# The drive matrices on VectorE in three passes, angles from short tables, and another order of the own-token stage

**Profile.** The page is one execution under the profiler, slowest core; times in us unless marked ns, Lnnn a source line. Parts: engine busy times, 40 slices in busy tenths (PEclk is TensorE's granted clock), DMA queues, the critical chain, the costliest instruction groups (busy, mean ns, idle before and its releaser), DMA issues. The chain is left out here.

```text
span 479.8 us, 5949 instructions; the slowest of 8 cores (471.7 to 479.8 us)
## 1 busy us (share of the span) xinstructions
PE 422.6 (88%) x2111; PEld 292.9 (61%) x2112; DVE 363.8 (76%) x573; ACT 236.9 (49%) x412; POOL 156.1 (33%) x158
## 2 busy tenths in 40 slices
PE   2989899897999999889869998589998996499994
PEld 1668577676888878767634474356586574244441
DVE  3815999799645789886988899699486689989542
ACT  4537855559556542423433350636134289587221
POOL 0003216322234343276649995460000033300000
PEclk9999999999899999999998999599995799799999
DMA  8896647284757512021022953017152304900051
GB/s 223 259 333 194 215 142 272 96 286 159 236 181 259 193 69 89 0 99 78 0 87 76 123 146 109 1 20 84 63 154 44 66 1 119 356 8 2 7 191 65
DMA packets 29573, 61.28 MB, mean 128 GB/s; under 512 B 14728, under 2 KB 16552, under 8 KB 28136
## 3 DMA queue, kind: packets, MB, share of 16 engines
q1 hardware_dynamic: 29544, 60.90, 43.4%
HBM read 55.12 MB, written 4.59 MB: 124 GB/s over the span
## 5 line engine op out<-in xcount | busy, mean ns | idle before, releaser
L923 PE MATMUL all_acc<-past_w_hi,past_x_hi 128*128 128x512 f32 x176 | 73.0, 415 | 11.4 <-DVE past_w_lo L776 9.2
L580 DVE TENSOR_TENSOR past_x_lo<-all_weights,past_x_hi 128x1024 fp32r<-128x1024 f32 x32 | 41.3, 1292 | 44.7 <-ACT past_x_hi L445 44.4
L285 PE MATMUL all_acc<-all_weights 128*128 128x512 f16 x312 | 72.6, 391 | 0.0
L923 PE MATMUL all_acc<-past_w_hi,past_x_lo 128*128 128x512 f32 x176 | 69.5, 395 | 0.0
L923 PE MATMUL all_acc<-past_w_lo,past_x_hi 128*128 128x512 f32 x176 | 69.4, 394 | 0.0
L445 ACT CAST past_x_hi<-all_weights 128x1024 fp32r<-128x1024 f32 x32 | 33.4, 1044 | 49.6 <-PE all_acc L923 19.6
L285 PEld LDWEIGHTS all_acc<-all_weights 128*128 128x128 f16 x312 | 31.0, 102 | 37.5 <-issue 5.2
L248 ACT ACTIVATE all_weights<-all_weights,all_gain_scaled 128x256 f16<-128x256 f32 x48 | 22.4, 502 | 53.7 <-DVE all_top L236 33.2
L923 PEld LDWEIGHTS all_acc<-past_w_hi,past_x_hi 128*128 128x128 f32 x176 | 33.6, 191 | 20.4 <-DVE past_x_lo L580 11.0
L256 DVE SCALAR_TENSOR_TENSOR all_weights<-all_weights,all_gain_scaled 128x256 f16<-128x256 f32 x56 | 39.7, 749 | 7.6 <-ACT all_weights L248 7.2
L452 ACT ACTIVATE all_weights<-all_weights 128x1024 f32<-128x1024 f32 x32 | 33.7, 1053 | 12.7 <-DMA all_weights<-in_x_tok 12.6
(11 more groups left out here) (329 smaller groups left out, 871.2 us busy)
## 6 DMA issues: line engine op xcount, KB each, us to landing
all_weights<-in_x_t SPq DMA_DIRECT2D x32, 512.0 KB, 6.0
all_weights<-in_x_tok SPq DMA_DIRECT2D x32, 512.0 KB, 5.4
all_weights<-in_w SPq DMA_DIRECT2D x7, 1024.0 KB, 7.8
all_weights<-in_w_out SPq DMA_DIRECT2D x1, 2560.0 KB, 12.4
past_u<-in_w SPq DMA_DIRECT2D x4, 512.0 KB, 8.4
own_cos<-in_x_tok SPq DMA_DIRECT2D x4, 512.0 KB, 9.0
out<-own_sin SPq DMA_DIRECT2D x8, 256.0 KB, 2.1
all_weights<-in_w_out SPq DMA_DIRECT2D x1, 1536.0 KB, 7.6
```

The costliest lines, as they stand in the source:

```text
L285: last = nc.tensor.matmul(out, w[:, k, c0:c0 + P], x[:, k, :], start=m == 0, stop=m == last_step)
L580: nc.vector.tensor_tensor(x_lo[:, t % 3], raw[t % 3], x_hi[:, t % 3], SUB).then_inc(lo_ready, 1)
L923: last = nc.tensor.matmul(acc[t % 3], x[:, t % 3, k, :], w[:, k, :], start=m == 0, stop=m == len(steps) - 1)
```

**Old kernel.**

| what | value |
|---|---|
| median of 3 runs | 479.96 us |
| the profiled execution's own time | 481.57 us |
| its span, slowest core | 479.8 us (cores 471.7 to 479.8) |
| TensorE matmuls | 422.6 us busy, 88% |
| VectorE | 363.8 us, 76% |
| ScalarE | 236.9 us, 49% |
| GpSimd | 156.1 us, 33% |
| granted clock of TensorE, mean by core | 0.955 to 0.972 |
| 255 to 285 us: TensorE / VectorE / GpSimd busy | 30.0 / 27.0 / 28.4 us |
| 285 to 315 us: the same | 21.4 / 25.1 / 17.9 us |
| granted clock, 300 to 315 us | 0.66 |
| granted clock, 360 to 375 us | 0.56 |

**Task.**

```python
def reference(x, ...):
    z = rmsnorm(x, norm_g) @ w_in
    u, g_ssm, q, k, v, g_attn = split(z)
    # S5: per group, A and B discretised, s[t] = A s[t-1] + B u[t], y = Re(C s) + D u
    y_ssm = glu(gelu(s5(u))) * silu(g_ssm)
    # window 128 = own chunk + previous chunk, T5 bias, sinks
    y_attn = softmax_attention(q, k, v) * silu(g_attn)
    return rmsnorm(x + concat(y_ssm, y_attn) @ w_out, final_norm_g)
```

**Change tried.** Four things change in own_tokens, and one in the stage before it.

- The drive matrices: 24 products and sums of 512 columns on GpSimd become three passes of 4096 columns on VectorE.
- The angles: instead of 65 angles for each group made on GpSimd in four passes of 2080 columns, with VectorE rounding in between, GpSimd makes 16 (a coarse and a fine table of 8) and VectorE adds them in one broadcast pass of 2048, rounds and subtracts.
- The order: VectorE makes the drive matrices before piece 4 and the output powers after piece 5, and the taps are made after turn(2) instead of before turn_drive. ScalarE takes the sines ahead of move(7) and the first rows of piece 4 ahead of move(4). ScalarE again makes the high half of piece 6, which VectorE made alone.
- Load of piece 7 is issued ahead of the Toeplitz copies.
- Three rows of piece 2 (rows 5 to 7) move from the end of the stage before into own_tokens.

```diff
...
+        if p > 1:
+            pe.wait_ge(self.piece_scale, p - 1)
...
-                        self.piece_hi(act, 2, range(0, 3))
+                        self.piece_hi(act, 2, range(0, 2))
-                        self.piece_hi(act, 2, range(3, 6))
+                        self.piece_hi(act, 2, range(2, 5))
-                        self.piece_hi(act, 2, range(6, KT))
+                        self.piece_hi(act, 2, range(5, 7))
...
-                    for k in {9: range(0, 2), 11: range(2, 5), 13: range(5, KT)}.get(n, ()):
+                    for k in {9: range(0, 1), 11: range(1, 4), 13: range(4, 5)}.get(n, ()):
...
-                        pe.wait_ge(self.piece_scale, 1)
...
-            cos, sin = sb("cos", [P, GROUPS, STEPS + 1]), sb("sin", [P, GROUPS, STEPS + 1])
+            cos, sin = sb("cos", [P, GROUPS, STEPS]), sb("sin", [P, GROUPS, STEPS])
...
+            short, short_whole, short_lo = (self.gate_ssm[:, n, :].rearrange("p (g k) -> p g k", g=GROUPS) for n in range(3))
...
+                sp.wait_ge(proj_done, last_use(4) + 1)
+                self.load_piece(sp, 7)
+                sp.dma_start(mask[:, :], i["mask"]).then_inc(mask_loaded, 16)
-                sp.wait_ge(proj_done, last_use(4) + 1)
-                self.load_piece(sp, 7)
-                sp.dma_start(mask[:, :], i["mask"]).then_inc(mask_loaded, 16)
...
-                        pe.wait_ge(line_ready, 1)
+                        pe.wait_ge(in_moved, GROUPS // 4)
...
-                    pe.wait_ge(taps_moved, GROUPS // 4)
+                        pe.wait_ge(line_ready, 1)
...
+                        pe.wait_ge(taps_moved, GROUPS // 4)
...
                     project(n)
                 self.spread_energy(pe, 5, top_ps)
                 project(8)
-                for n in range(GROUPS // 4):
-                    tap(n)
+                project(9)
                 for n in range(GROUPS // 4):
                     turn_drive(n)
                 self.spread_energy(pe, 6, top_ps)
-                project(9)
+                project(10)
                 drive_quarter(0)
-                project(10)
                 drive_quarter(1)
                 turn(0)
                 project(11)
                 drive_quarter(2)
-                project(12)
                 turn(1)
                 turn(2)
-                outputs(0)
+                for n in range(GROUPS // 4):
+                    tap(n)
+                project(12)
                 drive_quarter(3)
                 turn(3)
                 turn(4)
+                outputs(0)
                 pe.wait_ge(moved, 12)
                 self.spread_energy(pe, 7, last_top_ps)
                 outputs(1)
...
+                    if q == 0:
+                        act.wait_ge(ca_ready, 1)
...
+                def sines():
+                    act.wait_ge(angle, 1)
+                    nc.scalar.activation(cos[:, :, :], sin[:, :, :], ACT.Sin, scale=math.pi).then_inc(half_sin, 1)
+                    act.wait_ge(half_sin, 1)
+                    nc.scalar.activation(cos[:, :, :], cos[:, :, :], ACT.Square)
+                    nc.scalar.activation(sin[:, :, :], sin[:, :, :], ACT.Sin, scale=6.2831845).then_inc(trig, 1)
+                def move_in(n):
+                    act.wait_ge(in_done, n + 1)
+                    nc.scalar.copy(w_in[:, 4 * n:4 * n + 4, :].rearrange("p g c -> p (g c)"), y_ps[:, n % 2, :]).then_inc(in_moved, 1)
+                self.piece_hi(act, 2, range(7, KT))
-                self.piece_hi(act, 4)
+                self.square_piece(act, 5)
+                self.piece_hi(act, 4, range(0, 4))
+                self.piece_hi(act, 4, range(4, KT))
-                self.square_piece(act, 5)
+                sines()
-                    act.wait_ge(in_done, n + 1)
-                    nc.scalar.copy(w_in[:, 4 * n:4 * n + 4, :].rearrange("p g c -> p (g c)"), y_ps[:, n % 2, :]).then_inc(in_moved, 1)
-                act.wait_ge(angle, 1)
-                nc.scalar.activation(cos[:, :, :], sin[:, :, :], ACT.Sin, scale=math.pi).then_inc(half_sin, 1)
-                act.wait_ge(half_sin, 1)
-                nc.scalar.activation(cos[:, :, :], cos[:, :, :], ACT.Square)
-                nc.scalar.activation(sin[:, :, :], sin[:, :, :], ACT.Sin, scale=6.2831845).then_inc(trig, 1)
+                    move_in(n)
+                self.piece_hi(act, 6)
+                move(10)
-                move(10)
...
-                def prepare_alone(p):
-                    self.scale_piece(v, p, top_ps)
-                    v.wait_ge(self.piece_scale, p)
-                    for k in range(KT):
-                        raw, hi, _ = self.piece(p)
-                        if k >= 2:
-                            v.wait_ge(self.w_lo_done, KT * p + k - 1)
-                        nc.vector.tensor_scalar(hi[:, k, :], raw[:, k, :], self.gain_scaled[:, p, k:k + 1], None,
-                                                MUL).then_inc(self.w_hi_done, 1)
-                        self.piece_lo_row(v, p, k)
-                def output_powers(between):
+                def drive_powers():
+                    g_in = w_in[:, :, :].rearrange("p g (j h) -> p g j h", h=GROUP)
+                    other = flat[:, 0:GROUPS * P].rearrange("p (g j h) -> p g j h", g=GROUPS, h=GROUP)
+                    full = [P, GROUPS, STEP, GROUP]
+                    b_re, b_im = (self.bb[:, n].unsqueeze(2).to_broadcast(full) for n in range(2))
+                    falling = pw[:, 0:STEP, :, :].rearrange("p l x g -> p x g l")[:, :, :, ::-1]
+                    re, im = (falling[:, x].unsqueeze(3).to_broadcast(full) for x in range(2))
+                    tt(g_in, b_re, re, MUL)
+                    tt(other, b_im, im, MUL)
+                    nc.vector.tensor_tensor(g_in, g_in, other, ADD).then_inc(g_ready, 1)
+                    v.wait_ge(g_ready, 1)
+                def output_powers():
-                    between()
...
-                def whole_turns(n):
-                    v.wait_ge(wound, n + 1)
-                    nc.vector.tensor_scalar(cos[:, :, :], sin[:, :, :], ROUND, ROUND, ADD, SUB).then_inc(whole_ready, 1)
-                    v.wait_ge(whole_ready, n + 1)
+                def angles():
+                    full = [P, GROUPS, STEP, STEP]
+                    v.wait_ge(wound, 1)
+                    tt(sin[:, :, :].rearrange("p g (a b) -> p g a b", b=STEP), short[:, :, 0:STEP].unsqueeze(3).to_broadcast(full),
+                       short[:, :, STEP:].unsqueeze(2).to_broadcast(full), ADD)
+                    ts(cos[:, :, :], sin[:, :, :], ROUND, ROUND, ADD, SUB)
+                    nc.vector.tensor_tensor(sin[:, :, :], sin[:, :, :], cos[:, :, :], SUB).then_inc(angle, 1)
...
                 c.link(nc.vector.memset(rho[:, :, 0:1], 0.0))
                 ts(glu_b, glu_b, 0.5, None, MUL, ALU.bypass)
                 ts(minus_sink[:, :], sink, -1.0, None, MUL, ALU.bypass)
+                for k in range(5, KT):
+                    self.piece_lo_row(v, 2, k)
                 prepare(3)
                 v.wait_ge(line_done, 1)
                 nc.vector.tensor_copy(line, y_ps[0:HEADS, 0, 0:LINE]).then_inc(line_ready, 1)
                 skips()
-                output_powers(lambda: prepare(4))
+                angles()
+                first_state()
+                drive_powers()
+                prepare(4)
+                prepare(5)
+                output_powers()
                 v.wait_ge(ca_ready, 1)
-                prepare(5)
-                whole_turns(0)
-                move_taps()
-                first_state()
-                whole_turns(1)
-                nc.vector.tensor_tensor(sin[:, :, :], sin[:, :, :], cos[:, :, :], SUB).then_inc(angle, 1)
-                prepare_alone(6)
+                prepare(6)
                 v.wait_ge(trig, 1)
                 nc.vector.tensor_scalar(cos[:, :, :], cos[:, :, :], -2.0, 1.0, MUL, ADD).then_inc(tables_ready, 1)
                 v.wait_ge(tables_ready, 1)
                 scan_quarter(0)
+                finish_state(1)
+                move_taps()
                 v.wait_ge(moved, 11)
                 measure_gate(slice(0, 2))
-                finish_state(1)
                 scan_quarter(2)
                 measure_gate(slice(2, 4))
                 finish_state(3)
...
-                g_in = w_in[:, :, :].rearrange("p g (j h) -> p g j h", h=GROUP)
-                def drive_powers(js):
-                    for j in js:
-                        l = STEP - 1 - j
-                        c.link(nc.gpsimd.tensor_tensor(g_in[:, :, j, :], self.bb[:, 0], over_h(self.pw[:, l, 0]), MUL))
-                        c.link(nc.gpsimd.tensor_tensor(tp, self.bb[:, 1], over_h(self.pw[:, l, 1]), MUL))
-                        if j < STEP - 1:
-                            c.link(nc.gpsimd.tensor_tensor(g_in[:, :, j, :], g_in[:, :, j, :], tp, ADD))
-                full = [P, GROUPS, STEPS + 1]
-                over_k = lambda x: x.unsqueeze(2).to_broadcast(full)
```

(26 more changed lines are left out.)

**After the run.** New time over old: 1.0634, so slower.

| | before | after |
|---|---|---|
| median, 6 executions each | 480.25 us | 510.9 us (509.94 to 511.76) |
| ratio | | 1.0634, 95% interval 1.0578 to 1.069 |
| the profiled execution's own time | 481.57 us | 509.94 us |
| spans of its cores | 471.7 to 479.8 us | 488.8 to 496.4 us (six cores), 507.6 and 508.1 us (cores 0 and 1) |

In a later measurement, beside the kernel before, the changed kernel took 508.56 us (median of 8); with all cores at the full clock it took 497.5 us (2 of the 8), and the ratio of those to the kernel before was 1.0367 (1.0305 to 1.0428).

What follows compares the result with a forecast made beforehand. VectorE was taken to set the pace between 251 and 365 us, nearly tied with TensorE in the changed stretch. finish_state(5) 9 to 10 us later, less 3.5 for the earlier start, gave 6 us more: 486 us, range 478 to 493.

Steps and rivals of the forecast that it cites:

- The stage starts about 3.5 us earlier: End of the earlier stage: three weight rows leave it, so own tokens start about 3.5 us earlier.
- VectorE gets 16 to 18 us back from GpSimd's silence: VectorE, pieces 3 and 4, output powers and skip addition: without GpSimd's 24 products, 16 to 18 us come back.
- Three passes at 4.4 us each: VectorE ahead of piece 4: three added passes of 4096, estimated at 4.4 us each, 13 us.
- TensorE stands 9 us at the halo projection and 8 to 10 us at projection 9: TensorE waits some 9 us for ScalarE's move behind piece 4's scale, then 8 to 10 us for move(7) behind the sines.
- The second sum: TensorE's pause at project(9), 8 to 10 us: three sine passes of 1.94 us and two table loads of 1.3 us.
- The first scan was then to begin no earlier after the stage's start: First scan in own_tokens: claimed to begin no earlier after the stage's start than before.
- finish_state(5) comes 9 to 10 us later: VectorE, third scanned quarter: 9 to 10 us later after the stage's start; less 3.5 that is 6 us.
- The sum: Between first and second scan: taps 7.32 us, with VectorE's copies about 9 us, where VectorE was idle 6.9 us.
- The rest is TensorE's queue and keeps the shift: From finish_state(5) on: what follows is TensorE's queue and keeps the 6 us shift.
- The two forecast pauses: TensorE's waits at the halo projection, some 9 us, and at project(9), 8 to 10 us.

**Why the prediction was wrong: the taps were moved, and what hangs on them was not counted.**

The forecast was 486 us with a range of 478 to 493; measured were 510.9 us, and 497.5 us where no core had the lower clock. The direction was right and the size was not. T is the start of the own-token stage. outputs(q) are the matmuls that give the outputs of quarter q, turn(n) those beside the scans, and finish_state(5) is VectorE's last step on the third scanned quarter, for which outputs(2) waits.

- The stage starts about 3.5 us earlier, with three weight rows fewer at the end of the one before. It started 3.7 us earlier (245.7 us against 249.4).
- VectorE gets 16 to 18 us back from GpSimd's silence. It got somewhat more: pieces 3 and 4, the output powers and the skip addition came down from 43.9 us to 24.0, by 19.9 us. In the Trainium skill, page "SBUF — State Buffer", section "SBUF: two separate sides", VectorE and GpSimd share a pair of ports that one of them holds alone for an instruction; a 4608-column addition of 8.31 us beside GpSimd's work and 4.96 us without it agrees with that.
- Three passes at 4.4 us each. They took 4.42. With only the drive matrices put back on GpSimd, the kernel took 496.7 us instead of 497.5: what VectorE then saves in passes it loses to GpSimd's company and to a wait of 4.76 us for ScalarE.
- TensorE stands 9 us at the halo projection and 8 to 10 us at projection 9. It stood 9.29 and 7.80 us. The second sum held two table loads of ScalarE; one stood there (1.28 us), and the three passes took 5.7 us. The first scan was then to begin no earlier after the stage's start: it began at T+83.3 against T+83.9.
- finish_state(5) comes 9 to 10 us later. This is the step that failed: it came 22.5 us later, at T+136.6 instead of T+114.1. The sum held the taps (7.45 us measured) and VectorE's copies of them, and nothing that hangs on them. Seven DMA copies fill the Toeplitz matrices from the taps; they took 10 us to issue and over 13 us to land, and TensorE stood 4.6 us for them. Its clock then fell to 0.50, and outputs(0) and outputs(1) took 7 us each instead of 3.6. Between them it stood 3.0 us more, as ScalarE squares piece 7 only behind the move of outputs(0), which the new order puts behind turn(4). That place was not in the sum either: all of outputs(0) now runs between the third scan and finish_state(5). Together this stretch took 24.4 us instead of 7.8.
- The rest is TensorE's queue and keeps the shift. It did, within 1.3 us, on cores at the full clock (109.8 us against 111.1). On three cores of the kernel before this stretch took 115.0 us, where the clock of 0.50 still lay on outputs(2) and what follows it.
- Not forecast at all: in some executions, of every kernel here, pairs of cores run at a lower clock, 0.81 in the traces. In the profiled execution two cores had it in this last stretch, which then took 125 to 126 us instead of 110. It goes with 13.4 of the 30.9 us (510.9 - 480.0).

The main cause of the loss at the full clock, 17.5 us, is the order: the taps behind the first scan, and outputs(0) behind turn(4). Put alone into the kernel before, this order lengthened the longest span of a core at the full clock by 16 to 17 us (from 477.5 to 479.1 us, to 494.0 to 495.9 us). With the old order put back in the changed kernel, 497.5 us came down to 483.9: 9.8 us by the early taps (487.7 us, measured on another chip) and 3.8 by the places of outputs(0) and projection 12. With the copies alone left out the kernel took 488.3 and 488.8 us, so they and what they bring on are about 9 us of it. The last 4 us over the kernel before lie mostly ahead of the first scan, which is then at T+92.3 against T+83.9, in a stage that starts 4 us earlier. The two forecast pauses still stood there, at 9.28 and 7.80 us; no run of the changed kernel took them away, so what they cost is not shown. The low clock of 0.50 was seen behind the waits and not isolated from them; the kernel before has it too, behind a wait of 1.76 us.

**What to carry to other kernels.**

When a step is moved later, follow everything that waits for its result, the copies in memory above all: work that ran unseen beside a scan becomes a wait when its consumer is next in the queue. Price the chain to its last consumer and not the engine time of the moved step. A wait of TensorE can cost more than its length: behind those of 4.6 and 3.0 us here, the matmuls for the outputs of two quarters took 7 us each instead of 3.6, at half the clock. Ask which work will stand behind a wait, and not only how long it is.

**What the runs showed of the hardware.**

The granted clock of 0.50, the level of 1.2 GHz, lay behind TensorE's waits: in the changed kernel, after waits of 1.21 and 4.61 us, it held from 359 to 380 us even while outputs(0) and outputs(1) ran, and four turning matmuls took 3.73 us where four took 1.88 at the full clock. In the kernel before a single wait of 1.76 us had it behind it: the same four turning matmuls took 3.75 us, and the window from 365 to 375 us was granted 0.50.

There is a clock of 0.81 beside these two levels. A projection took 6.47 us instead of 5.35 under it, a ratio of 1.21. It came to cores in pairs: cores 0 and 1 had it while 2 and 3 had not. On cores 0 and 1 it lay from 390 us to the end of the kernel. That is not always so: in another execution of the changed kernel core 4 had it from 320 us on and was back at 1.00 from 480 us. Where only the mean clock of a core was kept, it was mostly 0.89 to 0.92 on such pairs, against 0.93 to 0.98 on the others.

The Trainium skill, page "TensorE: Matmul & The Clock Gate", section "Seeing it yourself", names a peak-current limiter that takes a whole die to 13/16 of the clock, 1.95 GHz. The level agrees with the 0.81 of the trace; the extent does not, since here one pair of a die of four had it and the other not.
